# Two layers of a fused transformer kernel: work re-ordered on VectorE, ScalarE and TensorE

## The chip, the cores and the metric

One NeuronCore of a Trainium2 chip (trn2) runs the whole program in one launch. The metric is the device time of the execution in microseconds. The kernel before was timed three times; the profile is of one more execution.

## The reference, cut to what matters

Two blocks follow each other on 512 latent tokens (LAT, token tiles 2 to 5) and 256 context tokens (CTX, tiles 0 and 1) of width 1024. The kernel counts three layers: layer 0 is the first block, layers 1 and 2 are the second.

```
# layer 0: projections, differential attention (A), latent attention (B), output, SwiGLU
qb = (_rmsnorm(cq, q_a_norm) @ w_q_up).reshape(nb, s, B_HEADS, B_NOPE + B_ROPE)
kvb = (_rmsnorm(ckv, kv_a_norm) @ w_kv_up).reshape(nb, s, B_HEADS, B_NOPE + B_VDIM)
q_rope = _axial_rope(q_rope, row, col)
oa = _rmsnorm(oa, diff_subln) * (1 - lam_init)          # "cat": the attended rows of A

# layer 1: even mixer
qa, ka, va, qb, kb, vb = even_project(h, w_in, q_gain, k_gain)
qa = apply_rope(qa, cos, sin)                           # after rms_norm of each head

# layer 1: feed-forward with a convolution over the tokens
u = h @ w_up
acc = conv_b + up[:, 0:L] * conv_w[0] + up[:, 1:1+L] * conv_w[1] + up[:, 2:2+L] * conv_w[2]
a, g = jnp.split(acc, 2, axis=-1)
return (jax.nn.silu(g) * a) @ w_down
# around it: x = layer_norm(DN_ALPHA * x + m[5] * f, ln_g, ln_b); m = silu(c) @ ada_w + ada_b
```

## The kernel before, in words

Each engine has its own program: `tensor_program`, `vector_program`, `scalar_program`, `gpsimd_program`, `sync_program`. They are unrolled loops over the same units in the same order, bound by semaphores; an engine executes its program strictly in the order written. PSUM has 8 banks, which TensorE takes in turn (`take`), waiting until the last user of the bank has been read. Large products are made of three products of split operands (a high part rounded to fp32r by ScalarE, and a low part, original less high, by VectorE).

**Layer 0's up-projections (L1463 to L1512 on TensorE, L2667 to L2707 on VectorE, L3220 to L3256 on ScalarE, L3485 to L3494 on GpSimd).** They stand between attention A and attention B. For each of two head groups g there are ten units n = 10 g + i: i = 0 to 3 are query units (latent tiles, L1496, two products of 384 columns), i = 4 to 9 are key and value units (all six tiles, L1501, one product of 512 columns). A query unit is rotated by VectorE (`rope`, L1983 and L1987) and summed by GpSimd (L3490), the rest is copied by ScalarE. Of a key unit VectorE copies the keys (L2706), GpSimd the shared rotary part (L3494), ScalarE the values. Then TensorE transposes four heads (`turn_up`, L1474), and VectorE (odd n) or ScalarE (even n) copies the result (`turned_up`). Rows are built in one of three scratch places in X (n modulo 3, 640 columns each). The attended rows of A ("cat") are squared by ScalarE into the same columns of X, summed, inverted and scaled by VectorE (L2670, L1933, L1937, L2678), transposed by TensorE (`turn_cat`, L1482) and copied by ScalarE. In the kernel before all of this stands ahead of the units, save that TensorE makes unit 0 first and transposes cat behind it.

**Layer 1's projections (`project`, L948).** Units go in pairs, each pair in two halves (chunks 0 to 3 and 4 to 7 of the contraction). Query units (`qa`, 10 and 11 are the last) get a head norm and a rotation by VectorE, a sum by GpSimd (L3320) and a transpose by TensorE (`turn`, L925), which stands behind the first half (first unit) of the following pair, or behind the first unit of its second half (second unit). Kinds `kb` and `qb` are made with features on the partitions (L942, L943, L945) and aren't transposed. The low part of a half's weights is made by VectorE (L1975), in two pieces.

**Layer 1's feed-forward (`ffn`).** The plan has 34 steps (pi): chunks of 4, 2, 4, 4, 4, 4 hidden units; for each chunk first its "up" steps, one a unit, then two "down" steps, one for each half of the output. So up steps are pi 0 to 3, 6 and 7, 10 to 13, and so on. An up step has two groups: LAT (512 columns) and CTX (256). TensorE multiplies both (L1279 to L1281). ScalarE starts the convolution (L3138), VectorE adds its two other taps for two halves (L2552, L2555), ScalarE takes Silu (L3148), GpSimd multiplies (L3460), ScalarE makes the high part and VectorE the low part (L2562). A down step (L1350 to L1352) takes six banks, and VectorE multiplies its results by the gate (L2451); from the second chunk on GpSimd adds them to x (L3442). At the start of an iteration VectorE splits the next step's weights (L2351); at its end it does the step's norm products (`gained`, L2566 and L2569, of one token tile each) and then `step(bg, ffn_steps(L, pi))`, two steps of the modulation vectors (L1881, L1884: a multiply-add of a 128x1024 weight chunk into ACC for each of two vectors).

Of the kernel before, what the change touches and what calls it, by code (L numbers as in the profile page):

```python
# [646 lines left out]

def turned_by_dve(L, u):
    return u % 2 == 1
# [158 lines left out]
def tensor_program(k, e, w):  # L808
# [139 lines left out]
    def project(L):  # L948
        have, late = {v for v in range(2) if turned_ahead(L, v)}, []
        hh, hl = k.ht(L)  # L950
        values = unit_pairs(0, 4) if L == 0 else []
# [513 lines left out]
    todo = []  # L1465

    def turn_up(g, i, kind):
        n = 10 * g + i
        w.wait_ge(*(k.pl_rope(("up", n)) if kind == "qup" else k.pl_kr(("up", n))))
        w.wait_ge(*(k.ac_plain(("up", n)) if kind == "qup" else k.dv_bank(("up", n))))  # L1470
# [16 lines left out]
    for g in range(2):  # L1487
        wq, wkv = k.ring(0, 2 + 2 * g, 2, 384), k.ring(0, 3 + 2 * g, 1, 512)
        for i in range(10):
            n = 10 * g + i  # L1490
            tt = LAT[i] if i < 4 else ALL[i - 4]
            if i < 4:
                w.wait_ge(*k.ring_in[2 + 2 * g](("qup", g)))
                b = take(("proj", "up", n))
                for c in range(2):
                    m = e.matmul(PS[:, b, 0:384], CQT[:, c, (tt - 2) * P:(tt - 1) * P], wq[:, c, :], start=c == 0, stop=c == 1)  # L1496
                m.then_inc(*k.pe_proj.up(("qup", g, tt)))
            else:
                w.wait_ge(*k.ring_in[3 + 2 * g](("kvup", g)))
                b = take(("proj", "up", n))  # L1500
                e.matmul(PS[:, b, :], CKVT[:, tt * P:(tt + 1) * P], wkv[:, 0, :], start=True,  # L1501
                         stop=True).then_inc(*k.pe_proj.up(("kvup", g, tt)))
            freed[b] = [k.ac_plain(("up", n))]
            if n == 0:
                for x in LAT:
                    turn_cat(x)
            for f in todo:
                turn_up(*f)
            todo = [(g, i, "qup" if i < 4 else "kvup")]
        for f in todo:  # L1510
            turn_up(*f)
        todo = []  # L1512
# [351 lines left out]
def vector_program(k, e, w):  # L1864
# [568 lines left out]
    def ffn(L, bg):  # L2433
# [37 lines left out]

        def last_added(tt, h):
# [54 lines left out]
        for pi, q in enumerate(plan):  # L2527
# [8 lines left out]
            if q[0] == "up":  # L2536
                i = ups.index(pi)
                for gi, (vec, tts) in enumerate(groups):
# [8 lines left out]
                    else:  # L2547
                        z = y[1]
                        for j in range(2):
# [6 lines left out]
                                                   in1=y[j][:, 0:T - 1], op0=ALU.mult, op1=ALU.add).then_inc(*k.dv_y.up((L, pi, gi, j)))  # L2556
                    if apart(L, pi + 2):
# [5 lines left out]
                for tt in gained(L, pi):  # L2563
                    w.wait_ge(*k.mid_turned(L, tt))
                    w.wait_ge(*k.lg_in[0](("a", L)))
                    e.tensor_tensor(k.x(tt), k.x(tt), k.ln_gain("a", L)[:, 0:1024], ALU.mult).then_inc(*k.dv_sub.up(("a", L, tt)))  # L2566
                    w.wait_ge(*k.dv_sub(("a", L, tt)))
                    w.wait_ge(*k.lg_in[1](("a", L)))
                    e.tensor_tensor(k.x(tt), k.x(tt), k.ln_gain("a", L)[:, 1024:2048], ALU.add).then_inc(*k.dv_ln.up(("a", L, tt)))  # L2569
# [49 lines left out]
            step(bg, ffn_steps(L, pi))  # L2619
# [48 lines left out]
    for i, tt in enumerate(LAT):  # L2668
# [1013 lines left out]
```

## Time and profile before

| what | value |
|---|---|
| median of 3 runs | 2449.92 us (2448.49 to 2453.35) |
| the profiled execution | 2452.42 us |
| its span, first to last instruction | 2450.6 us |
| mean granted TensorE clock | 0.983 of full speed |
| TensorE matmul busy | 2332.1 us (95%) |
| VectorE busy | 1538.5 us (63%) |
| ScalarE busy | 950.2 us (39%) |
| GpSimd busy | 344.4 us (14%) |

The engines' spans are modelled for pipelined matmuls, so that neighbouring ones overlap in the rows: the start of the next one is the better mark. "Idle before" is the time that an engine had nothing to do before an instruction, with the instruction that ended it. The lines are those of the kernel before.

### The profile page before, as it was taken

The page shows a single profiled execution, that of the slowest core. Times are in us where ns is not written, and L with a number is a line of the kernel's source. Part 1 is how long each engine was busy: PE and PEld are TensorE (multiplying, and loading weights), DVE is VectorE, ACT ScalarE, POOL GpSimd, SP SyncE. Part 2 cuts the span into 40 slices and gives each one's busy share as a digit, 9 for nine tenths or more (in the row PEclk, how much of TensorE's full clock was granted, in tenths as well). Part 3 has the DMA queues.
Part 4 walks back from the last instruction along what each step waited for, and adds up shares of the span by engine and source line. Part 5 has one row for each costly group of instructions (what it writes and reads, how often), then busy time and mean ns, then how long its engine had stood idle before and what let it go on. Part 6 is the DMA issues. An engine that isn't in the chain of part 4 may idle for free.

```text
span 2450.6 us, 33133 instructions
## 1 busy us (share of the span) xinstructions
PE 2332.1 (95%) x13146; PEld 1891.7 (77%) x13146; DVE 1538.5 (63%) x2465; ACT 950.2 (39%) x1768; POOL 344.4 (14%) x455
## 2 busy tenths in 40 slices
PE   6998999999999899999999999999999999999998
PEld 3876567888887778777877787888887778788886
DVE  3647686566767642566778765556474667765457
ACT  4336454422212511566242232322352774433333
POOL 0110100000012200101000313223111110100131
PEclk8999999999999899999999999999999999999999
DMA  6430024744544212110322342333122103332321
GB/s 261 134 113 1 26 91 163 250 155 155 189 133 158 95 44 80 68 62 31 142 68 83 112 146 70 120 120 121 61 78 78 36 9 148 138 120 86 103 84 72
DMA packets 79178, 257.58 MB, mean 105 GB/s; under 512 B 5680, under 2 KB 10416, under 8 KB 70576
## 3 DMA queue, kind: packets, MB, share of 16 engines
q1 hardware_dynamic: 65024, 205.01, 24.2%
q0 software_dynamic: 12704, 46.14, 5.4%
q10 hardware_dynamic: 1296, 4.30, 0.4%
q8 instruction: 105, 1.72, 0.3%
q14 instruction: 49, 0.40, 0.1%
HBM read 246.00 MB, written 9.44 MB: 104 GB/s over the span
## 4 chain that ended last, share of the span: by engine, by line
PE 76%; DVE 13%; ACT 4%; issue 3%; DMA 2%; POOL 2%; ACTq 0%; POOLq 0%; DVEq 0%
PE PS L1279 9%; PE PS L1280 9%; PE PS L1281 9%; PE PS L1350 5%; PE PS L1352 5%; PE PS L1351 5%; PE PS L1156 4%; PE PS L1175 3%; PE PS L1195 3%; PE PS L987 3%; PE PS L990 3%; PE PS L988 3%; PE PS L1248 1%; PE PS L1044 1%; PE PS L1251 1%
## 5 line engine op out<-in xcount | busy, mean ns | idle before, releaser
L1279 PE MATMUL PS<-HH,WH 128*128 128x512 f32 (+1 forms) x1088 | 421.9, 388 | 9.2 <-DVE TMP L2555 4.6
L1280 PE MATMUL PS<-HL,WH 128*128 128x512 f32 (+1 forms) x1088 | 417.9, 384 | 0.0
L1281 PE MATMUL PS<-HH,WL 128*128 128x512 f32 (+1 forms) x1088 | 417.7, 384 | 0.0
L2738 ACT ACTIVATE WH<-STG 128x1024 fp32r<-128x1024 f32 (+1 forms) x202 | 196.8, 1022 | 280.2 <-PE PS L1352 243.1
L2351 DVE TENSOR_TENSOR WL<-STG,WH 128x1024 fp32r<-128x1024 f32 (+1 forms) x202 | 243.0, 1244 | 37.8 <-ACT WH L2738 37.8
L1350 PE MATMUL PS<-WH,AH 128*128 128x512 f32 x600 | 237.8, 396 | 15.7 <-DVE LOW L2451 7.6
L1279 PEld LDWEIGHTS PS<-HH,WH 128*128 128x128 f32 x1088 | 205.1, 189 | 54.0 <-issue 5.7
L1281 PEld LDWEIGHTS PS<-HH,WL 128*128 128x128 f32 x1088 | 205.2, 189 | 40.7
L1280 PEld LDWEIGHTS PS<-HL,WH 128*128 128x128 f32 x1088 | 205.4, 189 | 40.2 <-issue 1.0
L1352 PE MATMUL PS<-WH,AL 128*128 128x512 f32 x600 | 235.7, 393 | 0.0
L1351 PE MATMUL PS<-WL,AH 128*128 128x512 f32 x600 | 235.6, 393 | 0.0
L1884 DVE SCALAR_TENSOR_TENSOR ACC<-ADAW,CS,ACC 128x1024 f32<-128x1024 f32 x168 | 215.9, 1323 | 22.4 <-PE PS L990 14.4
L3442 POOL TENSOR_TENSOR X<-X,LOW 128x512 f32<-128x512 f32 x96 | 141.9, 1501 | 418.2 <-DVE LOW L2451 418.2
L3138 ACT ACTIVATE TMP<-PS,COLS 128x512 f32<-128x512 f32 (+1 forms) x132 | 91.7, 702 | 203.7 <-PE PS L1281 203.6
L987 PE MATMUL PS<-PW,HTH 128*128 128x512 f32 (+3 forms) x432 | 160.3, 371 | 4.1 <-ACT HTH L2738 1.8
L990 PE MATMUL PS<-PW,HTL 128*128 128x512 f32 (+3 forms) x432 | 159.0, 368 | 4.4 <-DVE HTL L1944 4.4
L2562 DVE TENSOR_TENSOR AL<-TMP,AH 128x512 fp32r<-128x512 f32 x88 | 55.1, 626 | 171.1 <-ACT AH L2738 171.1
L3460 POOL TENSOR_TENSOR TMP<-TMP 128x512 f32<-128x512 f32 x66 | 72.9, 1104 | 627.7 <-ACT TMP L3148 627.7
L988 PE MATMUL PS<-PW,HTH 128*128 128x512 f32 (+3 forms) x432 | 157.6, 365 | 0.0
L1350 PEld LDWEIGHTS PS<-WH,AH 128*128 128x128 f32 x600 | 114.1, 190 | 42.7 <-issue 7.6
L2451 DVE TENSOR_TENSOR LOW<-PS,G 128x512 f32<-128x512 f32 x128 | 85.9, 687 | 86.8 <-PE PS L1352 82.4
L2552 DVE SCALAR_TENSOR_TENSOR TMP<-PS,COLS,TMP 128x511 f32<-128x511 f32 (+1 forms) x132 | 86.5, 656 | 79.1 <-ACT TMP L3138 78.9
(273 smaller groups left out, 4453.7 us busy)
## 6 DMA issues: line engine op xcount, KB each, us to landing
STG<-in_w_up SPq DMA_DIRECT2D x66, 1024.0 KB, 5.9
ADAW<-in_w_ada SPq DMA_DIRECT2D x96, 512.0 KB, 3.8
STG<-in_w_down SPq DMA_DIRECT2D x20, 1024.0 KB, 5.2
ADAW<-in_w_ada POOLq DMA_DIRECT2D x32, 512.0 KB, 4.0
STG<-in_w_ffn_out SPq DMA_DIRECT2D x10, 1024.0 KB, 6.9
STG<-in_ev_w_in SPq DMA_DIRECT2D x8, 1024.0 KB, 5.2
STG<-in_w_in SPq DMA_DIRECT2D x6, 1024.0 KB, 6.9
spill<-X POOLq DMA_DIRECT2D x10, 512.0 KB, 5.1
```

The costliest lines, as they stand in the source:

```text
L987: e.matmul(PS[:, b, 0:n], hh[:, c, s], wh[:, i, :], start=c == 0, stop=False)
L988: e.matmul(PS[:, b, 0:n], hh[:, c, s], wl[:, i, :], start=False, stop=False)
L990: m = e.matmul(PS[:, b, 0:n], hl[:, c, s], wh[:, i, :], start=False, stop=c == 7)
L1279: e.matmul(out, h_, hh, start=c == 0, stop=False)
L1280: e.matmul(out, h_, hl, start=False, stop=False)
L1281: return e.matmul(out, l_, hh, start=False, stop=c == 7)
L1350: e.matmul(PS[:, b, :], ah, wh[:, i, :], start=first, stop=False)
L1351: e.matmul(PS[:, b, :], ah, wl[:, i, :], start=False, stop=False)
L1352: m = e.matmul(PS[:, b, :], al, wh[:, i, :], start=False, stop=last)
L1884: e.scalar_tensor_tensor(out=a, in0=raw, scalar=k.CS[:, col:col + 1], in1=a, op0=ALU.mult, op1=ALU.add).then_inc(*k.dv_ada.up((i, c, v)))
L2351: e.tensor_tensor(lo[:, x], raw[:, x], hi[:, x].bitcast(F32), ALU.subtract).then_inc(*k.dv_wlo.up((L, pi, i)))
L2738: return e.activation(dst, src, ACT.Copy)
```

## The change

Four edits, none of which adds or removes arithmetic.

1. Layer 0's up-projections: in each group the six key units come first and the four query units last (`up_unit`). The squares of cat go to HT in place of X. VectorE's sums, variance, root and scaling of cat stand between the first six units, ScalarE's root behind unit 1, and the transposes of cat behind unit 6.
2. Layer 1's projections, in the `kb` and `qb` branch only: the transposes of the first late unit move from behind the first half of the pair to behind the first unit of its second half, those of the second late unit from there to behind the first half of the next pair.
3. Layer 1's feed-forward on VectorE: in up steps 0, 6, 7, 10, 11 and 12 one modulation step stands in each group between the convolution and the low part, in place of two at the end.
4. Same place, up steps 2 and 3: one norm product (with its sum) in each group between convolution and low part; step 2's third one stays at the end.

```diff
+def up_unit(n):
+    g, i = n // 10, (n + 4) % 10
+    return g, i, LAT[i] if i < 4 else ALL[i - 4]
+CAT_TURNED = 6
@@ tensor_program, project @@
-                            if (h, u) == (1, pair[0][0]) and len(late) > 1:
-                                turn_late(L, late[1:])
+                            if (h, u) == (1, pair[0][0]):
+                                turn_late(L, late[:1])
                         if h == 0:
                             if pair is pairs[-1]:
                                 m.then_inc(*k.pe_half.up((L, pi)))
-                            turn_late(L, late[:1])
-                    late = pair
+                            turn_late(L, later)
+                    late, later = pair, late[1:]
@@ tensor_program, up-projections @@
+    for n in range(20):
+        g, i, tt = up_unit(n)
...
+        freed[b] = [k.ac_plain(("up", n))]
+        if n % 10:
+            turn_up(n - 1)
+        if n == CAT_TURNED:
+            for x in LAT:
+                turn_cat(x)
+        if n % 10 == 9:
+            turn_up(n)
@@ vector_program, ffn @@
+def step_by_group(L, pi):
+    return L == 1 and pi in (0, 6, 7, 10, 11, 12)
+def gained_by_group(L, pi):
+    return L == 1 and pi in (2, 3)
...
+                    if step_by_group(L, pi):
+                        step(bg)
+                    if gained_by_group(L, pi):
+                        gain(gained(L, pi)[gi])
                     if apart(L, pi + 2):
                         split_up(L, pi + 2)
                     AH, AL = k.acts(L, us)[gi]
                     lc = q[2] - us[0]
                     w.wait_ge(*k.ac_hi((L, pi, gi)))
                     e.tensor_tensor(AL[:, lc, :], z, AH[:, lc, :].bitcast(F32), ALU.subtract).then_inc(*k.dv_lo.up((L, pi, gi)))
...
-            step(bg, ffn_steps(L, pi))
+            if not step_by_group(L, pi):
+                step(bg, ffn_steps(L, pi))
@@ vector_program, up-projections @@
+    for n in range(20):
...
+        if n % 10:
+            turned_up(n - 1)
+        if n >= 3:
+            w.wait_ge(*k.pe_turn(("up", n - 3)))
...
+        if n % 10 == 9:
+            turned_up(n)
+        if n < 2:
+            cat_sum(2 * n)
+            cat_sum(2 * n + 1)
+        if n == 1:
+            w.wait_ge(*k.dv_sum(("cat", 3)))
+            variance("cat", ss, sa, 1.0 / 128, 1e-6)
+        if n == 2:
+            root_inverse("cat", sa, sr)
+        if 2 <= n < 6:
+            cat_scaled(n - 2)
@@ scalar_program @@
-            w.wait_ge(*k.pe_proj(("kvup", 1, 5)))
+            w.wait_ge(*k.pe_proj(("qup", 1, 5)))
...
-        e.activation(X[:, 512 * i:512 * i + 512], k.x(tt)[:, 0:512], ACT.Square).then_inc(*k.ac_sq.up(("cat", i)))
+        e.activation(k.att[0]["HT"][:, 512 * i:512 * i + 512], k.x(tt)[:, 0:512], ACT.Square).then_inc(*k.ac_sq.up(("cat", i)))
@@ gpsimd_program @@
+    w.wait_ge(*k.pe_pt(("A", 0, 1)))
     for n in range(20):
-            w.wait_ge(*(k.pe_turn(("up", n - 3)) if n >= 3 else k.dv_sum(("cat", 3))))
+            if n >= 3:
+                w.wait_ge(*k.pe_turn(("up", n - 3)))
```

## Rows read from the trace of the kernel before

**Rows 1.** The page, busy time, share of the span and instructions of each engine.
```profile
PE 2332.1 (95%) x13146; PEld 1891.7 (77%) x13146; DVE 1538.5 (63%) x2465; ACT 950.2 (39%) x1768; POOL 344.4 (14%) x455
```
**Rows 2.** Waits: who waited for whom, total us, times, longest us.
```profile
DVE AL L2562 <- ACT AH L2738: 171.1, 87, 2.7
```
**Rows 3.** Timeline of TensorE, layer 0's up-projections: start us, us, instruction, idle before.
```profile
236.66 1.55 PE L1496 MATMUL PS<-RB,LOW 128*128 128x384 f32 x4
241.86 3.68 PE L1482 MATMUL PS<-CON,X 128*128 128x128 f32 x16 [3.65 <-DVE X L2678]
...
248.04 1.46 PE L1496 MATMUL PS<-RB,LOW 128*128 128x384 f32 x4
...
249.77 1.46 PE L1496 MATMUL PS<-RB,LOW 128*128 128x384 f32 x4
...
255.12 0.61 PE L1474 MATMUL PS<-CON,X 128*96 128x128 f32 x4 [0.30 <-issue]
...
258.19 0.61 PE L1474 MATMUL PS<-CON,X 128*96 128x128 f32 x4 [0.30 <-issue]
...
280.39 2.82 PE L1044 MATMUL PS<-REG 96*128 96x512 f32 x8 [0.83 <-DVE REG L2690]
```
**Rows 4.** Timeline of VectorE, same stretch: sums and scaling of cat.
```profile
237.74 2.47 DVE L2670 TENSOR_REDUCE SM<-X 128x4 f32<-128x512 f32 x4 [2.91 <-ACT X L3222]
...
241.12 2.50 DVE L2678 TENSOR_TENSOR X<-X,SM 128x512 f32<-128x512 f32 x4
```
**Rows 5.** Windows: stretch, us, busy us (instructions) by engine, granted clock, DMA, GB/s.
```profile
241.80:245.60 3.80, 3.74 (x17) 3.74 (x18) 2.28 (x7) 2.09 (x4) 0.45 (x1) 0.50 0.00 0
```
**Rows 6.** Timelines of TensorE, VectorE, GpSimd, and a window, layer 1's first key pairs.
```profile
889.68 0.66 PE L925 MATMUL PS<-CON,X 128*128 128x128 f32 x4 [2.38 <-POOL X L3320]
...
896.05 1.12 PE L925 MATMUL PS<-CON,X 128*128 128x128 f32 x4 [2.98 <-POOL X L3320]
...
899.29 0.27 PE L945 MATMUL PS<-HTL,PW 128*128 128x256 f32 x1
...
887.28 3.42 DVE L1975 TENSOR_TENSOR PW<-STG,PW 128x1024 fp32r<-128x1024 f32 x2
...
887.44 2.18 POOL L3320 TENSOR_TENSOR X<-X 128x512 f32<-128x512 f32 x1 [8.26 <-DVE X L1987]
...
896.00:897.00 1.00, 0.94 (x5) 0.95 (x6) 0.00 (x0) 0.00 (x0) 0.00 (x1) 0.50 0.00 0
```
**Rows 7.** Timeline of TensorE, layer 1's feed-forward: the stops before down steps.
```profile
1307.24 0.47 PE L1350 MATMUL PS<-WH,AH 128*128 128x512 f32 x1 [1.01 <-DVE TMP L2555]
...
1326.20 0.77 PE L1350 MATMUL PS<-WH,AH 128*128 128x512 f32 x1 [2.40 <-DVE LOW L2451]
...
1391.80 0.77 PE L1350 MATMUL PS<-WH,AH 128*128 128x512 f32 x1 [4.63 <-DVE LOW L2451]
...
1474.46 0.47 PE L1350 MATMUL PS<-WH,AH 128*128 128x512 f32 x1 [3.43 <-DVE TMP L2555]
```
**Rows 8.** Windows behind two of the stops.
```profile
1326.20:1329.00 2.80, 2.80 (x7) 2.22 (x8) 2.73 (x5) 0.00 (x0) 0.00 (x0) 0.50 0.00 0
...
1391.80:1397.50 5.70, 5.70 (x14) 4.44 (x15) 5.52 (x6) 0.00 (x0) 5.70 (x4) 0.50 0.16 66
```
**Rows 9.** Timeline of VectorE, steps 6 to 8 of layer 1's feed-forward.
```profile
1364.51 0.42 DVE L2562 TENSOR_TENSOR AL<-TMP,AH 128x256 fp32r<-128x256 f32 x1 [1.75 <-ACT AH L2738]
1364.85 4.87 DVE L1884 SCALAR_TENSOR_TENSOR ACC<-ADAW,CS,ACC 128x1024 f32<-128x1024 f32 x4
...
1387.50 3.07 DVE L2451 TENSOR_TENSOR LOW<-PS,G 128x512 f32<-128x512 f32 x5
```
**Rows 10.** Timelines of VectorE and GpSimd where both work, and GpSimd alone.
```profile
567.23 5.90 DVE L1884 SCALAR_TENSOR_TENSOR ACC<-ADAW,CS,ACC 128x1024 f32<-128x1024 f32 x4
...
567.39 2.27 POOL L3442 TENSOR_TENSOR X<-X,LOW 128x512 f32<-128x512 f32 x1 [1.07 <-DVE LOW L2451]
...
1358.26 1.29 POOL L3460 TENSOR_TENSOR TMP<-TMP 128x512 f32<-128x512 f32 x1 [44.87 <-ACT TMP L3148]
```

More of the change, by code:

```diff
@@ L950, in project @@
         hh, hl = k.ht(L)
-        values = unit_pairs(0, 4) if L == 0 else []
+        values, later = unit_pairs(0, 4) if L == 0 else [], []
         for pi, (kind, c0, n, tts) in enumerate(PROJ[L]):
@@ L1464, in tensor_program, with turn_up @@
     CQT, CKVT, _ = k.latents()
[L1465 to L1470, printed above, removed]
+    def turn_up(n):
+        q = up_unit(n)[1] < 4
+        w.wait_ge(*(k.pl_rope(("up", n)) if q else k.pl_kr(("up", n))))
+        w.wait_ge(*(k.ac_plain(("up", n)) if q else k.dv_bank(("up", n))))
         b = take(("turn", "up", n))
@@ L1486, in tensor_program @@
     w.wait_ge(*k.dv_turned((0, 11)))
-    for g in range(2):
+    for n in range(20):
+        g, i, tt = up_unit(n)
         wq, wkv = k.ring(0, 2 + 2 * g, 2, 384), k.ring(0, 3 + 2 * g, 1, 512)
[L1489 to L1512, printed above, removed]
+        if i < 4:
+            w.wait_ge(*k.ring_in[2 + 2 * g](("qup", g)))
+            b = take(("proj", "up", n))
+            for c in range(2):
+                m = e.matmul(PS[:, b, 0:384], CQT[:, c, (tt - 2) * P:(tt - 1) * P], wq[:, c, :], start=c == 0, stop=c == 1)
+            m.then_inc(*k.pe_proj.up(("qup", g, tt)))
+        else:
+            w.wait_ge(*k.ring_in[3 + 2 * g](("kvup", g)))
+            b = take(("proj", "up", n))
+            e.matmul(PS[:, b, :], CKVT[:, tt * P:(tt + 1) * P], wkv[:, 0, :], start=True,
+                     stop=True).then_inc(*k.pe_proj.up(("kvup", g, tt)))
+        freed[b] = [k.ac_plain(("up", n))]
[6 more added lines that the diff above has]
+            turn_up(n)
     rot["set"], rot["n"] = [6, 7], 0
@@ L2562, in ffn @@
                     e.tensor_tensor(AL[:, lc, :], z, AH[:, lc, :].bitcast(F32), ALU.subtract).then_inc(*k.dv_lo.up((L, pi, gi)))
[L2563 to L2569, printed above, removed]
+                for tt in gained(L, pi)[2 if gained_by_group(L, pi) else 0:]:
+                    gain(tt)
             else:
@@ L3235, in turned_up @@
             copy(KB[:, :, (i - 4) * P:(i - 3) * P], src).then_inc(*k.ac_turned.up(("up", n)))
[L3237 to L3240 removed]
     w.wait_ge(*k.pe_end("A"))
[L3242 to L3256 removed]
+    for n in range(20):
+        g, i, tt = up_unit(n)
+        _, _, VB = b_views(k, g)
+        o = n % 3 * 640
+        ps = heads(k.ps(("proj", "up", n))[:, 0:384 if i < 4 else 512], 4)
+        if n % 10:
+            turned_up(n - 1)
+        if i < 4:
+            w.wait_ge(*k.dv_rope(("up", n)))
+            copy(heads(X[:, o:o + 384], 4)[:, :, 0:64], ps[:, :, 0:64]).then_inc(*k.ac_plain.up(("up", n)))
+        else:
+            w.wait_ge(*k.dv_bank(("up", n)))
+            copy(heads(VB[:, tt, :], 4), ps[:, :, 64:128]).then_inc(*k.ac_plain.up(("up", n)))
+        if n % 10 == 9:
+            turned_up(n)
+        if n == 1:
+            root("cat", k.small("sub", 0, 16, 16))
+        if n == CAT_TURNED:
+            for x in LAT:
+                w.wait_ge(*k.pe_turn(("cat", x)))
+                w.wait_ge(*k.dv_lam("sub"))
+                copy(k.x(x)[:, 0:512], k.ps(("cat", x)), k.NLT[:, 1:2]).then_inc(*k.ac_cat.up(x))
     pairs()
@@ L3492, in gpsimd_program @@
         else:
-            w.wait_ge(*(k.pe_turn(("up", n - 3)) if n >= 3 else k.dv_sum(("cat", 3))))
+            if n >= 3:
+                w.wait_ge(*k.pe_turn(("up", n - 3)))
             e.tensor_copy(ov[:, :, 64:96], bc_mid(KR[:, i - 4, :], 4)).then_inc(*k.pl_kr.up(("up", n)))
```

71 lines of the change are left out of this document (25 added, 46 removed).

## The prediction

> **What bounds the kernel now.** I read the page first: TensorE is busy 2332.1 us, 95% of the span, and VectorE 63% [rows 1]. The kernel ends when TensorE's queue ends, so only its stops, and the stretches at the lower clock behind them, are there to be won. The chain that ended last runs mostly through TensorE too, so I went on with the list of waits and with the timeline of TensorE in the three stretches that the diff touches.
>
> Stretch A, layer 0's up-projections, lies between the last result of the first attention and the first scores of the second: 236.66 to 280.39, 43.7 us [rows 3]. TensorE does one query unit, stops 3.65 us for VectorE's scaling of the attended rows (L2678), and then makes the 16 transposes of L1482 in 3.68 us at clock 0.50, its 1.2 GHz level [rows 3, 5].
>
> Stretch B, layer 1's projections: the transposes of the last two query units (L925) stand behind the first half of a key pair and behind the LAT product of its second half. TensorE stops 2.38 and 2.98 us for GpSimd's rotary sums (L3320), and after the second stop it runs at 0.50 [rows 6].
>
> Stretch C, layer 1's feed-forward: stops of 1.01, 2.40, 4.63 and 3.43 us before down-projections [rows 7], two of them with a half-clock stretch behind [rows 8]. VectorE releases all four: TensorE waits for PSUM banks, which VectorE frees late. In every unit VectorE idles 2.7 us before the 512-wide low part [rows 2] and 1.75 us before the 256-wide one [rows 9], waiting for Silu, GpSimd's product and the copy. Modulation steps and norm products come after those idles, in VectorE's full time.
>
> **Part A: key units first.** It removes no work and moves the square sums, the root and the scaling (2.47 and 2.50 us of VectorE [rows 4]) between the units. Squares go to HT, so the scratch in X is free at once and GpSimd can write the shared key-rope columns of the first three units early. TensorE's queue: a key unit with its transposes takes 1.53 us (258.19 less 255.12, for two), a query unit 1.73 (249.77 less 248.04) [rows 3]. The first group is 6 x 1.53 + 4 x 1.73 = 16.1 us. The 16 transposes at full clock take half of 3.68, 1.8 [rows 3, 5]; they are reached behind unit 6, at about 247.5. VectorE, from 237.4: two bank copies, four sums, variance, a turned copy, the third bank copy, root, then one scaling (a quarter of 2.50) behind each of four units; the last is done at about 246.8, so nobody waits for it. VectorE does make the third key unit late (bank copy at 242.0, TensorE ready at 241.0): one stop of 1.0. The group ends at 236.7 + 16.1 + 1.8 + 1.0 = 255.6. The second group has the same products and no transposes of cat; its wait for a rotary sum comes at its end: I count 16.1 + 0.5 for a late rotary sum + 0.8 for the last copy (the wait for L2690 ahead of the scores [rows 3]) = 17.4. The scores start at 273.0 in place of 280.4: a gain of 7.4 us. Bounds: 3.65 if only the stop goes and everything else stays; 8.7 if no wait is left but the last copy (2 x 16.1 + 1.8 + 0.8 = 34.8, and 0.2 of a start). I take 7.4, for the third key unit and the last rotary sum are late by the rows. The moved wait of ScalarE's output-weight copies (now for the last query unit) costs nothing: they are used only behind the second attention. No DMA is moved.
>
> **Part B: late turns.** Two sets of transposes move back, by half a pair each; nothing is added. TensorE ends the first half at 887.3 and now wants the low weights of the second half. VectorE makes them in two pieces from 887.28, 3.42 us, the second held up by GpSimd's sum (L3320 took 2.18) [rows 6]; the first piece is there at 888.5, the second at 890.7. So TensorE stops 1.3 us, multiplies chunks 4 and 5 (six products, 1.4 us), stops 0.8, then 1.4: 892.1. First transposes 0.4, CTX product 1.4 at full clock: 894.0. Before, the same point was 899.3 (the transposes of 896.05 took 1.12, and the products behind them ran at clock 0.50 [rows 6]). 5.3 less 0.4 for the second transposes, now behind the next half pair at about 901, with the sum there since 896.0: 4.9 us. Bounds: 3.5 if it waits for both pieces before it starts, 7.2 if for none. VectorE's own queue is now held at the copy of unit 11 until 901; behind it stands only the bank copy of a 256-wide unit, whose bank is asked for again four pairs of takes later. That costs nothing, and 0.7 if the cover were gone.
>
> **Part C: steps between convolution and low part.** Work of VectorE is the same; it moves into the idles. A modulation step is two operations of 1.22 (4.87 for four) [rows 9], a norm product with its sum the same width, 2.44. If they only filled the idle of 2.73 and 1.75, a unit would save 2.44 + 1.75 = 4.2. But GpSimd's product runs in just that idle. Rows of this trace show what happens then: four such steps took 5.90 in place of 4.87 when a GpSimd sum ran among them, and that sum took 2.27, where a GpSimd product of 512 columns that runs alone takes 1.29 [rows 10]. One waits for the other. So in the 512-wide group two operations and the product take 3.5 in place of 2.73: the low part is 0.8 later, 1.6 is saved. In the 256-wide group about 3.1 in place of 1.75: 1.3 later, 1.1 saved. 2.7 a unit.
>
> The Trainium skill states this in SBUF — State Buffer, § Who interferes with whom: a two-input VectorE operation and a GpSimd operation that reads SBUF exclude each other for a whole instruction. By it the sum is the one I take; without it, the first rival's. Rows 10 agree.
>
> Where it tells, stop by stop. Following VectorE's queue with these prices, it is 1.8 us earlier after unit 1 (unit 1's convolutions wait for TensorE and give some back), 3.3 after unit 2 and 5.5 after unit 3. (1) 1.01 before the down-projection of the first chunk: the 512-wide convolution of unit 3 now comes 3.3 earlier, so the stop goes: 1.0. (2) 2.40: VectorE's first four gated products must come 3.4 earlier (2.4, and 1.0 by which TensorE is ahead); 5.5 are there: it goes, and the slow stretch behind it, 2.8 us at 0.50 [rows 8] and a little of the next, which cost 1.5: 3.9 together. (3) 4.63: needs all six products of the two-unit chunk (3.07 for five, the sixth waiting for GpSimd) [rows 9]. Before, they start at 1387.50 behind steps and split; now the 256-wide low part ends about 2.2 later than its old 1381.5, and then only the split follows: 1384.9 to 1385.1. The stop shortens by 2.4 to about 2.2. Stops of 2.4 and 2.98 had slow stretches behind, one of 2.38 had none, 3.43 had none: so I leave the 2.8 us lost there (5.7 at 0.50 [rows 8]) as they are. (4) 3.43: VectorE fell behind TensorE from unit to unit of this chunk (the stop is what had gathered after four); with 2.7 less a unit it no longer does. The stop becomes convolution behind TensorE alone: 1.2. Gain 2.2. Sum 1.0 + 3.9 + 2.4 + 2.2 = 9.5. Bounds: 3.4 (only stops 1 and 2, no clock) and 13.8 (no exclusion, clock kept at stop 3). TensorE's stop at 1251.04, before the first step, stays. The weights by DMA land as before: the steps ask for them 2 to 5 us earlier, and GpSimd and SyncE release them by VectorE's own earlier steps.
>
> **Sum.** 7.4 + 4.9 + 9.5 = 21.8. The profiled execution took 2452.4 us (its span 2450.6 and 1.8 around it): 2430.6. The median of the runs shown is 2449.9, 2.5 lower; on its scale 2428.
>
> **Rivals.** (a) No exclusion, or the clock stays up behind shortened stops: C 13.8 and A 8.7 at their upper bounds, 27.4 in all: 2422. For it: stop 4 had no slow stretch; against: rows 10. 0.15. (b) TensorE's gains in C don't come: the later low parts hold it in the two-unit chunk and the next thing late (GpSimd's sums) takes the place of the stops. A and B, 12.3, and 1.7 of C: 14.0, so 2436. The six products' sixth already waits for GpSimd, which speaks for it; against: stops 1 and 2 don't hang on it. 0.18. (c) The other side: slower. In A TensorE now has many short stops instead of one long. If the clock stayed at its lower level through the whole stretch, its 34 us of work would take 34 more: 27 over before, less the 14.4 of B and C, 13 slower: 2463. It turns from gain to loss where more than 22 of the 34 us run at 1.2 GHz. For it speaks that the clock did fall here [rows 5], behind a stop of 3.65; against, that no stop as short as 1.0 has a slow stretch behind it: the first products behind the stop of 1307.24 took 0.47, behind that of 1326.20 0.77 [rows 7]. 0.03. The Trainium skill (TensorE: Matmul & The Clock Gate, § HAM oscillation — how this bites in real kernels) warns of just this, work and idle in turn that bring the slow clock back each time. (d) The change doesn't do what it says: the turns of B meet another wait of equal length (weights, banks) and A's waits move to rotary sums at the group's end; 2444 to 2450. Against: each releasing row is dated. 0.04.
>
> **Numbers.** Forecast 0.60, (a) 0.15, (b) 0.18, (c) 0.03, (d) 0.04. Time 2428, its own range 2424 to 2433. With (a) and most of (b): 2420 to 2438. Within 0.2% (5 us, about what a measurement of this kernel tells from no change): half of (d) and a remainder, 0.03; slower 0.03; faster 0.94.
>
> **What would show it.** In the profile after: A 36 to 38 us long with the cat transposes at full clock; no wait of L925 for L3320 in the key pair but one of about 2 us for L1975; GpSimd's product L3460 of 512 columns well over 1.29, or two-input steps of 2.3 us at L1884 and L2566; the stops at 1307 and 1326 gone, that at 1391 about half. Wrong: slow clock in A, L3460 unchanged (then a), or waits of L1350 for L2562 over 1 us (then b).

## The result, and the profile after

| | before | after |
|---|---|---|
| median (range) | 2449.20 us (2447.67 to 2453.35), 4 runs | 2429.14 us (2427.46 to 2431.32), 4 runs |
| the profiled execution | 2452.42 us | 2431.32 us |
| its span | 2450.6 us | 2429.5 us |
| mean granted clock | 0.983 | 0.988 |

The ratio is 0.9908, with a 95% interval of 0.9894 to 0.9921; a later set of runs gave 0.9908 (0.9894 to 0.9922) again. The forecast was 2428. Span against span it is 21.1 us less, where the sum said 21.8.

The page of the kernel after, in place of [rows 1]:

```profile
PE 2324.1 (96%) x13146; PEld 1885.6 (78%) x13146; DVE 1549.6 (64%) x2465; ACT 949.2 (39%) x1768; POOL 349.5 (14%) x455
```

The counts are the same: no work came or went. VectorE and GpSimd are 11.1 and 5.1 us busier with the same instructions. That is the exclusion at work, as will be seen. TensorE is 8.0 us less busy with the same products: it spent less time at the lower clock (its half-clock stretches add up to 60 us of this execution, against 86 before).

Since both kernels make the same products in the same order, the start of one product after can be taken from its start before. That difference, followed down TensorE's timeline, says where the time went. The table is worked out from starts in both timelines.

| from, to (start before) | changes by | what lies there |
|---|---|---|
| start to 236.66 | -2.75 | nothing edited; half-clock stretches elsewhere than before |
| 236.66 to 280.39, stretch A | +4.20 | edit 1 |
| 280.39 to 427.36 | -1.80 | a half-clock stretch right behind A |
| 427.36 to 882.99 | +1.83 | one at 745 is gone, those near 814 and 831 fall a little differently |
| 882.99 to 903.58, stretch B | +4.90 | edit 2 |
| 903.58 to 1229.79 | +1.26 | one at 1158 is gone, one at 998 comes at nearly the same products |
| 1229.79 to 1508.47, stretch C | +13.15 | edits 3 and 4 |
| 1508.47 to the end | +0.32 | |

So the total was right, and two of its three terms were not: A gave 4.2 in place of 7.4, C 13.2 in place of 9.5, and B its 4.9. The stretches between, where nothing was edited, move by up to 2.8 us and nearly cancel (-1.1).

**Stretch A.** TensorE's timeline after, against [rows 3]:

```profile
239.41 1.98 PE L1507 MATMUL PS<-RB,LOW 128*128 128x512 f32 x4
...
245.04 0.61 PE L1482 MATMUL PS<-CON,X 128*96 128x128 f32 x4 [0.84 <-DVE X L2728]
...
250.29 1.91 PE L1490 MATMUL PS<-CON,X 128*128 128x128 f32 x16
...
257.58 0.64 PE L1482 MATMUL PS<-CON,X 128*96 128x128 f32 x4 [0.48 <-POOL X L3526]
...
271.63 0.64 PE L1482 MATMUL PS<-CON,X 128*96 128x128 f32 x4 [0.48 <-POOL X L3526]
...
275.77 0.64 PE L1482 MATMUL PS<-CON,X 128*96 128x128 f32 x4 [0.48 <-POOL X L3526]
277.46 0.61 PE L1482 MATMUL PS<-CON,X 128*96 128x128 f32 x4 [1.05 <-ACT X L2771]
278.94 4.51 PE L1053 MATMUL PS<-REG 96*128 96x512 f32 x8 [0.87 <-DVE REG L2710]
```

The stop of 3.65 is gone and the 16 transposes of cat (L1490) take 1.91 at full clock, as forecast. But a query unit makes its transposes 0.48 late every second time, and the last one of a group about 1.0 late. At 259.22 the list says 1.00 for GpSimd's sum (L3526); that sum had ended at 258.22. GpSimd's row and ScalarE's rows show who it really was:

```profile
257.77 0.45 POOL L3526 TENSOR_TENSOR X<-X 128x128 f32<-128x128 f32 x1 [0.25 <-DVE X L2001]
```
```profile
257.02 0.38 ACT L2771 ACTIVATE X<-PS 128x256 f32<-128x256 f32 x1 [1.93 <-DVE X L2001]
258.26 0.59 ACT L2772 ACTIVATE REG<-PS 96x512 f32<-96x512 f32 x1 [0.85 <-PE PS L1482]
258.75 0.37 ACT L2771 ACTIVATE X<-PS 128x256 f32<-128x256 f32 x1
```

The plain copy (L2771) of the last unit stands behind the turned copy (L2772) of the unit ahead, and that one waits for TensorE's transposes.

**Stretch B.** TensorE after, against [rows 6]: two stops for the low weights (1.25 and 0.57, forecast 1.3 and 0.8), and both sets of transposes without a wait, at full clock.

```profile
887.08 0.50 PE L951 MATMUL PS<-HTH,PW 128*128 128x512 f32 x1 [1.25 <-DVE PW L1989]
889.30 0.50 PE L951 MATMUL PS<-HTH,PW 128*128 128x512 f32 x1 [0.57 <-DVE PW L1989]
890.80 0.60 PE L934 MATMUL PS<-CON,X 128*128 128x128 f32 x4
896.85 0.60 PE L934 MATMUL PS<-CON,X 128*128 128x128 f32 x4
```

**Stretch C.** Of the four stops of [rows 7] two are left, the first of 1.96 with a half-clock stretch behind it that is shorter than in [rows 8] (1375 to 1379; before 1390 to 1398):

```profile
1374.25 0.47 PE L1359 MATMUL PS<-WH,AH 128*128 128x512 f32 x1 [1.96 <-DVE LOW L2465]
```
```profile
1375.40:1378.40 3.00, 3.00 (x9) 2.33 (x8) 3.00 (x2) 0.00 (x0) 3.00 (x3) 0.50 0.04 16
```

The second stop left is 1.24 at 1453.64 for the convolution (L2578). The price of the exclusion stands in VectorE's and GpSimd's timelines, first a norm product with its sum (L2490, L2493), then a modulation step, each in a group of 512 columns:

```profile
1293.69 1.22 DVE L2490 TENSOR_TENSOR X<-X,LOW 128x1024 f32<-128x1024 f32 x1
1294.94 2.20 DVE L2493 TENSOR_TENSOR X<-X,LOW 128x1024 f32<-128x1024 f32 x1
1297.06 0.68 DVE L2589 TENSOR_TENSOR AL<-TMP,AH 128x512 fp32r<-128x512 f32 x1
...
1342.99 3.51 DVE L1898 SCALAR_TENSOR_TENSOR ACC<-ADAW,CS,ACC 128x1024 f32<-128x1024 f32 x2
```
```profile
1294.52 1.54 POOL L3495 TENSOR_TENSOR TMP<-TMP 128x512 f32<-128x512 f32 x1 [9.88 <-ACT TMP L3181]
...
1343.82 1.60 POOL L3495 TENSOR_TENSOR TMP<-TMP 128x512 f32<-128x512 f32 x1 [42.53 <-ACT TMP L3181]
```

GpSimd's product starts at 1294.52, inside VectorE's first operation, which keeps its 1.22 and ends at 1294.91. The second operation starts at 1294.94, while the product runs to 1296.06, and takes 2.20, 0.98 more; the product takes 1.54 to 1.60 where it took 1.29 alone [rows 10]. Each gives way to the one that was there first. Two operations need 3.45 to 3.51 (forecast 3.5), in the group of 256 columns 2.95 (forecast 3.1). VectorE's total wait for the high part, 171.1 in [rows 2], is now

```profile
DVE AL L2589 <- ACT AH L2771: 135.2, 71, 2.7
```

that is 35.9 us and 16 waits less, for eight steps with two groups each. The 11.1 us by which VectorE is busier have to be taken off that: about 25 us of VectorE's time were won, 3.1 a unit where the forecast had 2.7.

### The profile page after: what moved, and what is told of

Read it like the earlier page. It is cut to its first block, busy times and chain, and to the rows that moved or that the text cites. A ratio compares the mean times of both kernels' runs of the same rounds, so it can differ in the third digit from the quotient of the medians.

```text
span 2429.5 us, 33136 instructions
## 1 busy us (share of the span) xinstructions
PE 2324.1 (96%) x13146; PEld 1885.6 (78%) x13146; DVE 1549.6 (64%) x2465; ACT 949.2 (39%) x1768; POOL 349.5 (14%) x455
## 4 chain that ended last, share of the span: by engine, by line
PE 81%; DVE 9%; ACT 3%; issue 3%; DMA 2%; POOL 1%; SPq 1%; POOLq 0%; DVEq 0%; ACTq 0%
PE PS L1288 11%; PE PS L1289 11%; PE PS L1290 11%; PE PS L1359 5%; PE PS L1360 5%; PE PS L1361 5%; PE PS L1165 4%; PE PS L1204 3%; PE PS L1184 3%; PE PS L996 3%; PE PS L999 3%; PE PS L997 3%; PE PS L1053 1%; PE PS L1257 1%; PE PS L1260 1%
## 5 line engine op out<-in xcount | busy, mean ns | idle before, releaser
L2771 ACT ACTIVATE WH<-STG 128x1024 fp32r<-128x1024 f32 (+1 forms) x202 | 196.7, 1022 | 272.6 <-PE PS L1361 236.1
L2365 DVE TENSOR_TENSOR WL<-STG,WH 128x1024 fp32r<-128x1024 f32 (+1 forms) x202 | 241.8, 1238 | 37.0 <-ACT WH L2771 36.9
L1898 DVE SCALAR_TENSOR_TENSOR ACC<-ADAW,CS,ACC 128x1024 f32<-128x1024 f32 x168 | 225.4, 1377 | 21.8 <-PE PS L999 14.4
L3495 POOL TENSOR_TENSOR TMP<-TMP 128x512 f32<-128x512 f32 x66 | 79.3, 1202 | 610.9 <-ACT TMP L3181 610.9
```

The costliest lines, as they stand in the source:

```text
L1898: e.scalar_tensor_tensor(out=a, in0=raw, scalar=k.CS[:, col:col + 1], in1=a, op0=ALU.mult, op1=ALU.add).then_inc(*k.dv_ada.up((i, c, v)))
L2365: e.tensor_tensor(lo[:, x], raw[:, x], hi[:, x].bitcast(F32), ALU.subtract).then_inc(*k.dv_wlo.up((L, pi, i)))
L2771: return e.activation(dst, src, ACT.Copy)
```

## The experiments

All ratios are to the kernel before, run on the same chip, with 95% intervals (its own median was 2449.2 to 2452.8 us in the five sets). The lengths of the stretches are from each profile: A from the first up-projection to the first scores, C from the feed-forward's first product (1229.79 before) to that of step 16 (1508.47 before).

| kernel | ratio (interval) | median us | A | C |
|---|---|---|---|---|
| before | 1 | 2449.2 to 2452.8 | 43.73 | 278.68 |
| before again (one run) | | 2451.95 | 43.92 | 278.70 |
| edit 1 alone | 0.998 (0.997 to 0.999) | 2447.34 | 39.55 | 277.79 |
| edit 2 alone | 0.9977 (0.9968 to 0.9986) | 2446.92 | 44.01 | 277.65 |
| edit 3 alone | 0.9964 (0.9952 to 0.9977) | 2443.35 | 43.73 | 269.91 |
| edit 4 alone | 0.9976 (0.9967 to 0.9985) | 2445.65 | 42.55 | 274.11 |
| edits 3 and 4 | 0.9958 (0.9946 to 0.9971) | 2440.97 | 42.96 | 266.88 |
| after | 0.9908 (0.9894 to 0.9921) | 2429.14 | 39.53 | 265.53 |
| after again | 0.9908 (0.9894 to 0.9922) | 2428.95 | 39.55 | 265.44 |
| after, product shortened | 0.9895 (0.988 to 0.991) | 2425.01 | 39.54 | 262.54 |
| after, turned copies behind | 0.9905 (0.9891 to 0.9919) | 2426.87 | 36.83 | 265.42 |
| the same again | 0.9897 (0.9883 to 0.991) | 2426.34 | 36.83 | 265.42 |
| the same, steps later | 0.9935 (0.9922 to 0.9949) | 2436.45 | 36.82 | 274.72 |
| the same, split later | 0.99 (0.9883 to 0.9917) | 2426.50 | 36.82 | 267.54 |

### The four edits, one by one

**Edit 1 alone** (`up_unit`, cat between the units):

> The kernel before with edit 1 alone (key units first). Compared stretch by stretch, the changed kernel gained 4.2 us between the first up-projection and the first scores, and then lost 1.7 to a half-clock stretch right behind (granted clock 0.50 from 279 to 283), so 2.5 were left. Theory: that is what edit 1 does, and it is the smallest of the three parts: ratio to before 0.9990 (gain 2.5, 1.5 to 4.5), the same waits of 0.48, 1.0 and 1.05 for the last query units in the trace, and a half-clock stretch behind them. Rival 1, my forecast's term: 7.4 us gained, ratio 0.9970. Rival 2: the half-clock stretch behind it is chance, then 4.2, ratio 0.9983.

Measured 0.998, 5.2 us by the medians, and the stretch A is 39.55 us long: 4.2 gained, as in the kernel with all edits. There is no half-clock stretch behind it: the scores and what follows keep the 4.2. So the loss of 1.7 behind A in the trace of after does not always come with the edit. Rival 2 is what was measured, my theory of 2.5 was low, and the forecast's 7.4 (rival 1) is out by the length of A.

**Edit 2 alone** (`later`):

> The kernel before with edit 2 alone (late turns in the key pairs of layer 1). Theory: 4.9 us as forecast, two stops of 1.3 and 0.6 for the low weights in place of 2.38 and 2.98 for GpSimd's sums, no half clock behind them: ratio 0.9980. Rival: part of it belongs to half-clock stretches elsewhere, then nearer 3.5, ratio 0.9986.

Measured 0.9977, 5.6 us. From the first product of the pair to that at 903.58 the two timelines without the edit give 20.59 us, those with it 15.69 (after) and 15.70 (alone): 4.9, with both waits for the weights as in after. The rival is out.

**Edit 3 alone** (of the function's two versions, - is that of edits 3 and 4 together):

```diff
 def gained_by_group(L, pi):
-    return L == 1 and pi in (2, 3)
+    return False
```

> The kernel before with edit 3 alone (modulation steps between convolution and low part; norm products stay at the end). Theory: the stop of 4.63 falls to about 2.0 and that of 3.43 to about 1.2, as with both edits, since they hang on units 6 to 12; of the stop of 2.40 only a part goes (VectorE is 1.8 us earlier, 3.4 are needed for all), and the stop of 1.01 goes: 2.6 + 2.2 + 1.6 + 1.0 = 7.4, and 1.5 to 3 more if the half clock behind the stops goes: ratio 0.9958 to 0.9970. Rival: all of part C is in the steps (the norm products add nothing): 13 us, ratio 0.9946.

Measured 0.9964, 9.2 us; C is 8.8 shorter. The stops of 4.63 and 3.43 fell to 1.96 and 1.23, the half clock behind the first was gone in this execution (2.7 us), and that of 1.01 went. But the stop of 2.40 stayed whole:

```profile
1325.64 0.47 PE L1350 MATMUL PS<-WH,AH 128*128 128x512 f32 x1 [2.39 <-DVE LOW L2461]
```

I had expected 1.6 of it to go. The time that VectorE wins in step 0 is used up in unit 1, where it then waits for TensorE; what it wins there is not carried to the gated products behind unit 3.

**Edit 4 alone**:

```diff
 def step_by_group(L, pi):
-    return L == 1 and pi in (0, 6, 7, 10, 11, 12)
+    return False
```

> The kernel before with edit 4 alone (norm products of steps 2 and 3 between convolution and low part). Theory: it touches only the stops of 1.01 and 2.40: VectorE is 1.6 us earlier at the first (it goes) and 3 to 3.8 us at the second (it goes nearly, with the half clock behind it): 3.0 to 4.9 us, ratio 0.9980 to 0.9988; the stops of 4.63 and 3.43 stay as they are. Rival: without the step of unit 0 the second stop only shortens and its half-clock stretch stays: 2 us, ratio 0.9992.

Measured 0.9976, 5.9 to 6.9 us; C is 4.6 shorter, and would be 6.2 without a half-clock stretch that came at 1468. No stop is left before the first two down-projections, and no half clock behind them: 1.2 and 4.2 us there. The rival is out, and the theory's size, 3.0 to 4.9, was too low. Edits 3 and 4 divide the stops cleanly: the norm products took the second stop, the steps of units 6 to 12 the third and fourth, and either took the first.

**Edits 3 and 4 together**:

> The kernel before with edits 3 and 4 (all of part C), without A and B. Theory: its stops as in the changed kernel, 10.5 to 11.7 us gained behind step 0 (1.0 and 4.1 at the first two stops, 4.2 at the third, 2.2 at the fourth) and the 1.5 us of the half-clock stretch at 1250 only if that stretch does not come: ratio 0.9950 to 0.9957. Edits 3 and 4 alone gave 8.8 and 5.9 us by their traces; their sum is 14.7, but the stop of 1.01 goes only once. Rival: they help each other at the stop of 2.40 and give 15 or more: 0.9938.

Measured 0.9958, 10.3 us by the ratio; C is 11.8 shorter (1.2, 4.2, 4.2 and 2.2 at the four stops). The theory holds, at its upper edge. It is 1.35 less than in after, and the next point says why.

### The kernel before once more

> The kernel before once more, with its profile. It tells whether the half-clock stretches (granted clock 0.50 for 3.4 or 6.8 us) come at the same places in another execution. Theory: they hang on when TensorE reaches its stops, and stay where they were (240, 745, 813, 831, 895, 998, 1158, 1250, 1325, 1390) as long as nothing ahead of them moves by more than some tenths of a us. Rival: they come by chance, at other places.

From 240 on most half-clock stretches were at the same places, later by the 1.7 us by which this execution was late (those of the first 60 us were elsewhere). But the one at 1250 did not come, and one at 2087 did not either. This is what became of the time saved at 1250 (before again, TensorE, the first stop of [rows 7]):

```profile
1308.92 0.47 PE L1350 MATMUL PS<-WH,AH 128*128 128x512 f32 x1 [2.53 <-DVE TMP L2555]
```

The stop is 2.53 and not 1.01. With edit 1 alone and edit 2 alone, where that stretch was missing too, it was 2.51 and 2.52. At this place VectorE sets the pace: TensorE at full clock comes 1.5 us earlier and stops 1.5 longer. In the kernel after VectorE is early enough, and the whole 2.6 us are won (9.09 less 7.64 at 1272, and 10.26 less 9.09 at the stop). So the stop that I priced by its row at 1.0 was worth 1.0 or 2.6, according to the clock ahead of it, and the trace that I had was the low one.

### The exclusion, priced

```diff
+                    n = 8 if step_by_group(L, pi) or gained_by_group(L, pi) else T
-                    e.tensor_tensor(y[1], y[1], y[0], ALU.mult)...
+                    e.tensor_tensor(y[1][:, 0:n], y[1][:, 0:n], y[0][:, 0:n], ALU.mult)...
```

> The changed kernel, where GpSimd's product of Silu and value is made for 8 columns only in the up steps 0, 2, 3, 6, 7, 10, 11 and 12 of layer 1 (the rest of these products is left out), so that nothing of GpSimd lies beside the moved steps. It prices the exclusion. Theory: the second of the two VectorE operations falls from 2.2 to 1.22 us (512 group) and from 1.64 to 1.22 (256 group), each low part comes 1.0 and 0.5 us earlier; the stop of 1.96 before the down-projection of the two-unit chunk (two units, 3 us earlier) goes, with the half clock behind it, the stop of 1.24 stays since it is convolution behind TensorE: 3.7 us less than the changed kernel, ratio to before 0.9893. Rival (no exclusion): the operations keep their lengths and the time stays: 0.9908.

Measured 0.9895, 25.7 us less than before; on this scale after is 22.5 less. C is 3.0 shorter, all of it at the third stop. VectorE in step 6 and TensorE at the third stop, product shortened:

```profile
1340.38 2.47 DVE L1898 SCALAR_TENSOR_TENSOR ACC<-ADAW,CS,ACC 128x1024 f32<-128x1024 f32 x2
1342.77 0.69 DVE L2589 TENSOR_TENSOR AL<-TMP,AH 128x512 fp32r<-128x512 f32 x1
```
```profile
1368.61 1.07 PE L843 MATMUL PS<-ACC,CON 128*32 128x256 f32 x16
1370.33 0.47 PE L1359 MATMUL PS<-WH,AH 128*128 128x512 f32 x1 [0.66 <-DVE LOW L2465]
```

Two operations take 2.47 in place of 3.51. The stop falls from 1.96 to 0.66, where I had expected 0: VectorE then waits for TensorE somewhere else. The half clock behind it is gone, and the fourth stop stays at 1.23, for it is convolution behind TensorE. The 3 us are 1.3 at the stop and 1.6 at the half clock behind it, and that stretch was also missing with edit 3 alone, behind a stop of 1.96: it can't be put down to the stop's length with certainty.

GpSimd's short products show the other side of it. In steps 6 and 7 they took 0.51 and 0.72 in turn:

```profile
1341.21 0.51 POOL L3496 TENSOR_TENSOR TMP<-TMP 128x8 f32<-128x8 f32 x1 [43.84 <-ACT TMP L3181]
1346.00 0.72 POOL L3496 TENSOR_TENSOR TMP<-TMP 128x8 f32<-128x8 f32 x1 [4.28 <-ACT TMP L3181]
```

All 16 of them start while VectorE's first operation runs, and all 16 end 0.06 us behind its end, whether that is 0.45 us or 0.73 us after their own start. Their length is the wait for VectorE, and not their own work.

So the exclusion is shown in both directions. Its price in this kernel is 3 us at most, and not 4.3, the difference of the C terms between forecast and rival (a). At most, for the shortened product also ends the chain of Silu, product and copy sooner: with the whole product the low part of a 512-wide group would wait until 2.73 behind the convolution and not start at 2.47, so 0.26 of the 1.04 won there is not the exclusion's. No run separates the two. The Trainium skill, SBUF — State Buffer, § Who interferes with whom, has the same: of a two-input VectorE operation and a GpSimd operation that reads SBUF, the one that comes second is locked out until the first is done. The rows above agree.

### Stretch A, the term that failed

```diff
 # vector_program and scalar_program, up-projections
-        if n % 10:
+        if n % 10 and i > 3:
             turned_up(n - 1)
 ...
         if i < 4:
             (rotation on VectorE, plain copy on ScalarE)
+            turned_up(n - 1)
```

> The changed kernel, where VectorE and ScalarE take each query unit of layer 0's up-projections (rotation, plain copy) before the turned copy of the unit ahead of it. Theory: in the changed kernel the stretch is 39.5 us long in place of my 36.3 because the query units go in pairs of 4.14 us, not 2 x 1.73: the rotation stands behind a turned copy that waits for TensorE, so the rotary sum comes 0.48 late in each second unit, and the last unit of a group waits 1.0 for ScalarE's plain copy, that stands behind its turned copy. With the order changed the three waits of 0.48 go and those of 1.00 and 1.05 shrink to about 0.2 to 0.5: 2.5 to 3.2 us gained there, and 1.7 more if the half-clock stretch behind the stops goes. Ratio to before 0.9890 (0.9885 to 0.9900). Rival: the rotary chain itself (rotation, sum, transposes) sets the pace, then nothing is gained: 0.9908.

A is 36.83 long, 2.7 less than after, and at full clock throughout. TensorE in the second group (turned copies behind):

```profile
268.37 0.60 PE L1482 MATMUL PS<-CON,X 128*96 128x128 f32 x4
268.81 1.46 PE L1502 MATMUL PS<-RB,LOW 128*128 128x384 f32 x4
270.10 0.60 PE L1482 MATMUL PS<-CON,X 128*96 128x128 f32 x4
270.54 1.46 PE L1502 MATMUL PS<-RB,LOW 128*128 128x384 f32 x4
271.83 0.60 PE L1482 MATMUL PS<-CON,X 128*96 128x128 f32 x4
273.18 0.64 PE L1482 MATMUL PS<-CON,X 128*96 128x128 f32 x4 [0.74 <-POOL X L3528]
274.69 2.60 PE L1053 MATMUL PS<-REG 96*128 96x512 f32 x7 [0.87 <-DVE REG L2710]
```

Each query unit now takes 1.73 (268.81, 270.54), and the waits of 0.48 are gone. The last sum of a group is 0.74 late, for it really waits for the rotation now. The ratio, 0.9905, lay just outside the expected 0.9885 to 0.9900 and could not tell 2.7 us: its interval is 7 us wide. So both kernels ran once more, side by side:

> The changed kernel once more, on the same chip as the next two. Theory: 0.9908 to 0.9915 of before. Its profile tells whether the half-clock stretch behind the first scores (279 to 283) and the early ones belong to this kernel or to one execution: in the trace of the kernel with the shortened products, whose up-projections are the same, it did not come, so I expect it absent or present by chance, and the stops before the down-projections as they were (none, none, 1.96, 1.24). Rival: the stretch belongs to the stops at the end of the group and comes again.

> The kernel with rotation and plain copy ahead of the turned copy once more, beside the changed kernel. By its trace it gained 2.8 us in the up-projections (36.8 against 39.5 us), the ratios (0.9905 against 0.9908) could not tell. Theory: the 2.8 us are there in the time, 0.9988 of the changed kernel or 0.9897 of before. Rival: they are given back later: equal to the changed kernel within 1 us.

After again 2428.95 and the other 2426.34, 2.6 less, with A at 39.55 and 36.83. The medians agree with the traces, while the intervals of the two ratios (0.9894 to 0.9922 and 0.9883 to 0.991) overlap: the 2.7 us are shown by the traces of two executions of each, and only likely by the time. With the last kernel below, which equals it, it is the fastest of the kernels that compute everything. In after again no half-clock stretch came behind A (granted clock 1.00 from 277.4 to 281.0), with the same stops ahead of it as in the first trace. So these stops do not bring it every time. It is not the first execution's alone either: with the steps later (below), whose up-projections are those of the turned copies behind, a stretch from 275.1 to 278.5, right behind the end of A, cost 1.6 again. Of the eight profiles with edit 1 two have it.

### Two tries at the third stop

**Steps later** (four modulation steps in step 8, none in step 7):

```diff
-    return L == 1 and pi in (0, 6, 7, 10, 11, 12)
+    return L == 1 and pi in (0, 6, 10, 11, 12)
 ...
-                step(bg, ffn_steps(L, pi))
+                step(bg, {7: 0, 8: 4}.get(pi, 2) if L == 1 and pi in (7, 8) else ffn_steps(L, pi))
```

> The kernel of the run before, where VectorE makes the two modulation steps of up step 7 in the down step 8 behind it (four there, none in step 7). Theory: the stop of 1.96 before the down-projection of the two-unit chunk is VectorE's time in units 6 and 7, of which a step pair costs 2.0 (3.51 less 2.73, and 2.95 less 1.75 of idle): without one pair the stop falls to 0 to 0.3, the half-clock stretch behind it goes (1.7), and nothing else is late, for VectorE waits 1.8 and 2.2 us for ScalarE's convolution start in the steps after: 3.4 us less, 0.9883 of before if the run before is 0.9897. Rival: four steps (4.9 us) in step 8 make VectorE late for the next unit's convolution, and a stop of 1 to 3 us comes before the down-projection at step 14 or in TensorE's banks of unit 10: equal or 1 to 2 us more.

Measured 0.9935, 10 us slower than the kernel that it starts from: both the theory and the rival missed. VectorE was early, but TensorE stopped ahead of the stop that I meant:

```profile
1377.63 1.08 PE L843 MATMUL PS<-ACC,CON 128*32 128x256 f32 x8 [7.33 <-DVE ACC L1898]
1379.83 1.08 PE L843 MATMUL PS<-ACC,CON 128*32 128x256 f32 x8 [1.13 <-DVE ACC L1898]
```

L843 is TensorE's sum over the rows of the finished modulation vector. It stands at the end of step 8 and needs the step that I had moved behind it. Granted clock was at its lower level from 1374 to 1384. VectorE's four steps took 8.21 us there and not 4.9, beside GpSimd's sums. A step of the modulation has a due time, and edit 3 kept it, because it moved steps only inside their own unit.

**Split later** (the 1.28 us split of step 9's weights behind the gated products of step 8):

```diff
-                if not apart(L, pi + 1):
+                if not apart(L, pi + 1) and (L, pi) != (1, 8):
                     split_up(L, pi + 1)
 ...
                                 residual(g, h, tt)
+                    if (L, pi) == (1, 8):
+                        split_up(L, pi + 1)
```

> The kernel with the turned copies behind (the fastest so far), where VectorE splits the weights of step 9 (1.28 us) behind the gated products of step 8 in place of ahead of them. The stop of 1.96 before the down-projection of step 9 waits for the sixth of these products. Theory: the products come 1.28 earlier, but step 9 also wants the first half of the split weights (0.64 us behind the sixth product): the stop falls by 0.6 to 1.0, and the half-clock stretch behind it may go as it did with the shortened products, where the stop was 0.66: 0.6 to 2.7 us less, 0.9886 to 0.9895 of before if the kernel is at 0.9897. Rival: the sixth product waits for GpSimd's sums, which do not move: no change.

Measured 0.99 (median 2426.50, against 2426.34): nothing gained. C is 2.1 longer in this trace, 1.6 of it by a half-clock stretch at 1238 and 0.5 at the stop. TensorE there:

```profile
1369.86 0.47 PE L1359 MATMUL PS<-WH,AH 128*128 128x512 f32 x1 [1.65 <-DVE WL L2365]
1371.46 0.80 PE L1359 MATMUL PS<-WH,AH 128*128 128x512 f32 x1 [0.66 <-DVE WL L2365]
```

One stop of 1.96 for the banks became 1.65 and 0.66 for the weights, and the half clock stayed. The rival's result, by another way than it named: the releaser changed, and the stops did not get shorter (2.31 in all). The products did come early. I conclude that VectorE's queue as a whole is late at this place, so that its order no longer matters there; no further run tested that.

## Why the prediction was right, and where it was not

**What bounds the kernel** held: every us that was won or lost lies in a stop of TensorE or in a half-clock stretch.

**Part A, 7.4: wrong, 4.2.** The step that failed is "a query unit 1.73", read from the distance 248.04 to 249.77 [rows 3]. That was the fast one of each pair. In the same view of the kernel before, the transposes of one unit further on (251.71) have a wait of 0.48 for the rotary sum, and I took it for an event at the group's end. It comes in every second unit, since VectorE copies the turned result of odd units ahead of the next rotation. Two units are 4.14, not 3.46. Together with the last unit's wait for ScalarE (1.00 and 1.05, which I had as 0 and 0.5) the two groups take 20.26 and 19.27 where I counted 18.9 and 17.4. The rest of the step held: 1.9 for the transposes of cat at full clock, one stop of 0.84 for the third key unit (1.0), nobody waiting for the scaling. The order of the copies was the cause, for with them exchanged the stretch is 36.8, near the forecast's 36.3.

**Part B, 4.9: right**, in sum and in both stops.

**Part C, 9.5: the mechanism right, two sizes low, 13.2.** Price a unit 2.7, measured about 3.1. By stop:

- First, 1.0: measured 2.6. It hid 1.5 us of VectorE's lateness that half clock at 1250 had given TensorE.
- Second, 3.9: measured 4.2. But of the 5.5 us by which I had VectorE earlier, 1.8 were to come from the step of unit 0, and those were not there: edit 3 alone changed nothing at this stop, edit 4 alone did all.
- Third, 2.4: the stop fell from 4.63 to 1.96, 2.7; the half clock behind it, which I left at its full length, was shorter, 1.0 more; and 0.4 came just ahead of the stop, at TensorE's row sums (L834), which had waited for a modulation step (0.23). 4.2 in all.
- Fourth, 2.2: measured 2.2, the rest of 1.24 is convolution, as said.

**The rivals.** (a) no exclusion is out by the second operation's 2.20 and by the shortened product. What it said of the clock came in part. (b) did not come; the sixth product does wait for GpSimd, but 0.32. (c) did not come: granted clock 1.00 through all of A, with ten stops of 0.3 to 1.05 in it. (d) half came: A's waits did move, to rotary sums and to ScalarE's last plain copy, and cost 3.2. My chance of 0.04 for it left out that it could hold for one stretch alone.

That 2428 came out so near is luck: -3.2 in A and +3.7 in C nearly cancel, and the unedited stretches, which the forecast put at nothing, add -1.1. Of the +3.7 in C, 2.5 are half-clock stretches (1.5 at 1250, 1.0 behind the third stop), which come and go from one execution to the next.

## What to carry to other kernels

Where units take turns between two engines (odd and even), a distance of one unit is no rate: take it over a whole turn, and look at the waits of both kinds. A stop priced by one profile is a price at that profile's clock: if the stop's releaser is the pacing engine, time that TensorE gains ahead of it is only turned into a longer stop, and is set free when that engine comes earlier. Before a step is moved into an idle time, look up both who runs in that idle time on the other side of the shared access, and the last place at which its result is wanted.

## What the runs showed of the hardware

**Half-clock stretches come by place and by execution.** The granted clock fell to 0.50 in stretches, most of which cost TensorE 1.7 us or twice that; a few were longer, as one from 1870 to 1884 in after. In stretch A there was one of 6.8 us in four of the six profiles of kernels without edit 1, and one of 3.4 us in the other two (edit 4 alone, edits 3 and 4), though all six have the same code up to there. Before the down-projection at 744.49 TensorE stops 2.28 us in all kernels; with half clock behind it in the kernel before, and at full clock in after, whose row is the same:

```profile
745.50:748.50 3.00, 3.00 (x9) 2.33 (x8) 3.00 (x5) 0.00 (x0) 2.88 (x3) 0.52 0.76 270
```
```profile
744.83 0.47 PE L1359 MATMUL PS<-WH,AH 128*128 128x512 f32 x1 [2.28 <-DVE WL L2365]
...
745.00:749.00 4.00, 4.00 (x18) 3.29 (x18) 4.00 (x6) 0.00 (x0) 3.03 (x3) 1.00 0.69 225
```

The fourth stop of [rows 7], 3.43 us with none behind it, had one behind it in three other kernels (edits 1, 2 and 4 alone). So the length of a stop alone does not tell whether one follows. What does was not settled by these runs. The Trainium skill, TensorE: Matmul & The Clock Gate, § What's actually happening, says that the chip's look at the activity is not tied to the program's start, so that the same kernel meets it at another phase from run to run; the two traces of the kernel before, which from 240 on differ at 1250 and 2087 alone, can be read that way, but don't show it. Its § HAM oscillation — how this bites in real kernels tells of work and idle in turn bringing the slow clock back each time, in a kernel whose waits are several times as long as the stops here. Stretch A, with up to ten stops of 0.3 to 1.05 us, ran at full clock in all eight profiles with edit 1; so the warning did not come true for stops this short, and the page's own case was not met.

**A GpSimd product beside VectorE's two-input operations ends by VectorE's clock.** Alone, one of 512 columns takes 1.29 us and one of 256 columns 0.74. Of 8 columns, started inside such an operation, it took 0.45 to 0.73, and ended 0.06 us behind VectorE's operation all 16 times; what so short a product costs alone no run shows.

**An operation of VectorE with one SBUF tensor as input** (the first multiplication of a modulation vector, 1024 columns) takes 0.75 us (the median of 24 in the kernel before) where the multiply-add with two takes 1.28 (of 168).
